# A two-block network on one core: VectorE combines probabilities before it makes the low half of turned ones, with a new order of scores, of the attention's end and of the stage ends

## Chip, core and metric

The kernel runs on one core of a Trainium2 chip. The metric is the device time of one launch in microseconds, lower is better. Times are medians of several runs. One further run was taken with the hardware profiler, and all rows below are of that run.

## What is computed

Two blocks of two layers each, on 512 tokens of 1024 features, with 256 context tokens in the first layer, all in float32. The first block is a modulated network: per layer a feed-forward stage, a mixing stage and a second feed-forward stage, each behind an RMS norm whose shift, scale and gate come from a product of the condition with `w_mod`. Layer 0 mixes with a differential attention, layer 1 with a Fourier transform:

```python
mx = ada_params(c, w_mod[i], b_mod[i])                       # 9 vectors: shift, scale, gate of three stages
x = x + 0.5 * mx[2] * swiglu(modulate(rms_norm(x, norm_g[i, 0]), mx[0], mx[1]), ffn1_w_gu[i], ffn1_w_d[i])
...
s = jnp.einsum('bqhcd,bkhcd->bhcqk', q, k)                   # 8 heads, c = 2 halves of 64, 512 queries, 768 keys
p = jax.nn.softmax(s * (1.0 / math.sqrt(HEAD_DIM)), axis=-1)
a = p[:, :, 0] - lam * p[:, :, 1]
o = jnp.einsum('bhqk,bkhe->bqhe', a, v)                      # then an RMS norm per head and the product with w_o
...
x = x + mx[5] * fourier_mix(hx, fourier_w[f])                # layer 1 in place of the attention
```

The second block (per layer a mixer of four parts, a layer norm, a feed-forward stage with a convolution of width 3, a layer norm) works on the 512 tokens:

```python
mix = jnp.concatenate([o_a, o_b, o_c, o_d], axis=-1) @ w_out[l]
h = layer_norm(DEEPNORM_ALPHA * h + mix, ln_mix_g[l], ln_mix_b[l])
f = (jax.nn.silu(up[..., :D_FF]) * up[..., D_FF:]) @ ffn_w_down[l]
h = layer_norm(DEEPNORM_ALPHA * h + f, ln_ffn_g[l], ln_ffn_b[l])
```

## The kernel before, in words

**Layout and products.** Activations lie feature-major: 128 features on the partitions, tokens along the row, so X is eight tiles X(0) to X(7) of 128 x 512 (Y, the context, eight of 128 x 256). Every float32 factor is split into a high part, rounded to the format that TensorE multiplies, and a low part, the rest. A product is three matmuls: high by high, low by high, high by low. HH and HL are the halves of the normed input, AH and AL those of the inner activations.

**Weights.** They come as a stream of blocks of 128 x 1024, each with 8 units of 128 x 128, in the order in which TensorE uses them. SyncE loads a block into one of 4 RAW buffers; ScalarE casts it to WH (L933); VectorE makes WL = RAW − WH (L1436, in the mixer's blocks POOL does, L2108); there are 4 buffers of WH and WL. Some blocks of the stream are "T" blocks, parts of `w_mod`: VectorE multiplies them with the condition (L1463). The table `upto[name]` says up to which block an engine may work once the tile `name` lies in its order, and `stream(upto[name])` (L1427 on VectorE, L924 on ScalarE, L2099 on POOL) does what is pending up to there.

**Orders.** Each engine has its own program, written by hand, in which instructions wait for semaphores. So an instruction that waits holds up everything behind it on its engine. TensorE's products go through `lin` (L341), which takes PSUM banks in turn (`take`) or a named one (`hold`); two banks are kept for statistics and spreads.

**Stages.** f00 (feed-forward on 768 columns, three parts), at (attention), f01 and f10 (feed-forward), fo (Fourier), f11 (feed-forward), then in the second block m0, c0, m1, c1 and the end. In a feed-forward part a loop over f makes the gate and up tiles, and a loop over m makes the eight tiles of the down projection. For each m, VectorE calls `stream(upto["d", st, p, m])` and then evicts tile m into X(m) (L1570); ScalarE streams and then squares X(m) (L957); POOL adds the squares (L2147). Then comes the norm of the next stage: TensorE sums columns (`stat`), VectorE reduces (L1489, L1497), POOL takes the inverse root (L2126), TensorE spreads it over the partitions (`spread`), VectorE multiplies X (L1529), ScalarE scales and casts to HH, VectorE makes HL (L1539), and the first product starts. The second block does the like with a layer norm, where L1792 makes centred X(7). Ahead of the norms of at and fo, each engine's main program also calls `stream(upto["before at"])` and `stream(upto["before fo"])`.

**Attention.** 32 steps n = 4h + qt, for head h and quarter qt of the queries. In a step TensorE computes the scores of step n (banks 0 to 2; two row halves of 64 rows, c=0 and c=1, with keys that straddle bank 1), values of an earlier pair, and the turning of the combined probabilities of step n−1 (L408, bank 3). Beside that, head H = h+1 is made ready: in qt 0 the projection of k, with the turned values of v at its k=4 (L504, L507); in qt 1 the statistics of k and the projection of q; in qt 2 the statistics of q, the context part of v, the spread for the keys (`key_spread`) and `out_stat` of the finished head; in qt 3 `out_spread` and the projection of v. For H = 7 alone the projection of v stood in qt 2.

On VectorE a step is: `row_max(n)` (L1657), `p_split(n-1)` (L1640, the low half of the turned probabilities, which waits for ScalarE's copy of them, L1082), `combine(n)` (L1665 to L1670: reciprocals of the sums and the difference of the two softmaxes), and then the work of the quarter, with rotations, splits (L1609 is that of q) and streams. On ScalarE it is evictions, the exponentials of step n (L1101, two with their sums), the high half of the turned probabilities of n−1, and the work of the quarter.

In the last four steps there is no next head. There, TensorE makes the first part (heads 0 to 5) of the tiles of the output product `wo`, all in bank 5: tiles (0, 1), (2, 3), (4, 5) and (6,) in steps 28 to 31, tile 7 behind the loop, each evicted by `early_output` (L1676). Heads 6 and 7 follow for all eight tiles, and L1676 evicts them into X. The halves of the outputs of heads 0 to 5 (`o_split`, L1652 on VectorE, L1087 on ScalarE) were made at the end of step 27.

## Time and profile before

| | us |
|---|---|
| median of 3 runs | 3763.3 (3761.55 to 3763.44) |
| the profiled run | 3762.93 |
| its span | 3761.1 |
| TensorE busy | 3517.3 |
| VectorE busy | 1910.1 |
| ScalarE busy | 1269.8 |
| POOL busy | 364.9 |

The mean granted clock of TensorE over the span was 0.962. The busy time of TensorE is the union of its matmuls, and loads of weights overlap it. In the timeline a row tells start, duration, engine, line, operation, tiles, and in brackets how long the engine was idle ahead of it and which instruction ended that.

### The profile page before, as it was taken

Reading aid. Unit: us, or ns where it says so; the run is one execution under the profiler, and the core shown is the slowest. Engines: PE = TensorE matmul, PEld = TensorE weight load, DVE = VectorE, ACT = ScalarE, POOL = GpSimd, SP = SyncE. Lnnn points to the kernel's source line nnn. Section 1 sums busy time; section 2 is a strip of 40 time slices with the busy share of each in tenths; the row PEclk is TensorE's granted clock in tenths of the full one; section 3 lists DMA queues with packets and bytes.
Section 4 is the critical chain, followed back from the end, with each engine's and each line's share of the span. In section 5 each row is a group of like instructions: output and inputs, shape, how many; then the busy total and the mean of one; then the engine's idle time right before and its main releaser. Section 6 shows DMA issues by size and latency. Waiting matters only on the chain.

```text
span 3761.1 us, 40465 instructions
## 1 busy us (share of the span) xinstructions
PE 3517.3 (94%) x17064; PEld 2897.9 (77%) x17064; DVE 1910.1 (51%) x2662; ACT 1269.8 (34%) x1779; POOL 364.9 (10%) x216
## 2 busy tenths in 40 slices
PE   2999999899978999899999999989999998999998
PEld 2888887777767888788877888766788877678887
DVE  8434333566546454545344333486564648656464
ACT  4322122444434222322243222324342433444242
POOL 3311001111101000000000000320100033010001
PEclk9999999999989999999999999889999999989998
DMA  5423232011114454445222222210222322012221
GB/s 191 140 84 121 89 127 79 29 34 34 34 51 157 140 185 133 153 142 177 95 73 83 97 95 96 81 63 6 68 96 95 100 74 80 6 51 96 100 96 56
DMA packets 95798, 348.83 MB, mean 93 GB/s; under 512 B 10624, under 2 KB 11136, under 8 KB 95104
## 3 DMA queue, kind: packets, MB, share of 16 engines
q1 hardware_dynamic: 94320, 343.06, 27.5%
q10 hardware_dynamic: 1296, 3.18, 0.2%
q8 instruction: 134, 2.20, 0.2%
q14 instruction: 48, 0.39, 0.0%
HBM read 344.10 MB, written 2.10 MB: 92 GB/s over the span
## 4 chain that ended last, share of the span: by engine, by line
PE 84%; DVE 9%; ACT 4%; POOL 1%; issue 1%; DMA 0%; SPq 0%; ACTq 0%; DVEq 0%; POOLq 0%
PE PS L336 83%; DVE CAC L1840 2%; ACT G L1101 1%; DVE ST L1657 1%; PE PS L408 1%; DVE SCR L1463 1%; DVE WL L1436 1%; POOL SM L2126 1%; DVE PTL L1640 1%; DVE X L1812 0%; ACT HH L984 0%; ACT G L972 0%; ACT PTH L1082 0%; ACT WH L933 0%; DVE ST L1931 0%
## 5 line engine op out<-in xcount | busy, mean ns | idle before, releaser
L336 PE MATMUL PS<-HH,WH 128*128 128x512 f32 (+1 forms) x3120 | 1195.8, 383 | 53.8 <-DVE HL L1539 20.4
L336 PE MATMUL PS<-HL,WH 128*128 128x512 f32 (+1 forms) x3120 | 1178.0, 378 | 0.0
L336 PE MATMUL PS<-HH,WL 128*128 128x512 f32 (+1 forms) x3120 | 1174.6, 376 | 0.0
L1436 DVE TENSOR_TENSOR WL<-RAW,WH 128x1024 fp32r<-128x1024 f32 x462 | 575.6, 1246 | 1158.4 <-ACT WH L933 1158.3
L933 ACT ACTIVATE WH<-RAW 128x1024 fp32r<-128x1024 f32 x496 | 524.6, 1058 | 1316.6 <-PE PS L336 1306.0
L336 PEld LDWEIGHTS PS<-HH,WH 128*128 128x128 f32 x3120 | 595.7, 191 | 172.1 <-DVE HL L1539 22.8
L336 PEld LDWEIGHTS PS<-HL,WH 128*128 128x128 f32 x3120 | 596.0, 191 | 110.3 <-issue 5.8
L336 PEld LDWEIGHTS PS<-HH,WL 128*128 128x128 f32 x3120 | 593.8, 190 | 108.8
L336 PE MATMUL PS<-AH,WH 128*128 128x512 f32 x1392 | 525.1, 377 | 0.0
L336 PE MATMUL PS<-AL,WH 128*128 128x512 f32 x1392 | 524.8, 377 | 0.0
L336 PE MATMUL PS<-AH,WL 128*128 128x512 f32 x1392 | 523.4, 376 | 0.0
L336 PEld LDWEIGHTS PS<-AH,WH 128*128 128x128 f32 x1392 | 262.4, 189 | 49.1 <-issue 0.3
L336 PEld LDWEIGHTS PS<-AH,WL 128*128 128x128 f32 x1392 | 261.8, 188 | 48.6
L336 PEld LDWEIGHTS PS<-AL,WH 128*128 128x128 f32 x1392 | 262.2, 188 | 47.3
L1463 DVE CUSTOM_DVE_ANT_0 RAW<-RAW,PTF 128x1024 f32<-128x1024 f32 x128 | 154.2, 1238 | 26.6 <-POOL PTF L2119 26.6
L2170 POOL TENSOR_TENSOR ACC<-ACC,X 128x512 f32<-128x512 f32 x25 | 32.3, 1291 | 1268.1 <-DVE X L2059 691.2
L2147 POOL TENSOR_TENSOR ACC<-ACC,G 128x512 f32<-128x512 f32 (+1 forms) x30 | 42.8, 1428 | 1128.1 <-ACT G L957 827.3
L1007 ACT ACTIVATE AH<-G 128x512 fp32r<-128x512 f32 (+1 forms) x88 | 60.4, 686 | 210.1 <-DVE G L1553 210.1
L2126 POOL TENSOR_TENSOR SM<-SM,MH 128x4 f32<-128x4 f32 (+3 forms) x42 | 64.4, 1536 | 507.5 <-DVE SM L1497 507.3
L1840 DVE SCALAR_TENSOR_TENSOR CAC<-CIN,VB,CAC 128x512 f32<-128x512 f32 x120 | 107.2, 940 | 0.9
L1556 DVE TENSOR_TENSOR AL<-G,AH 128x512 fp32r<-128x512 f32 (+1 forms) x88 | 71.1, 808 | 66.2 <-ACT AH L1007 66.2
L2119 POOL TENSOR_TENSOR PTF<-RAW,PTF 128x1024 f32<-128x1024 f32 x28 | 79.0, 2821 | 220.3 <-ACT PTF L941 113.2
(277 smaller groups left out, 3279.8 us busy)
## 6 DMA issues: line engine op xcount, KB each, us to landing
RAW<-wst SPq DMA_DIRECT2D x640, 512.0 KB, 3.4
X<-xT SPq DMA_DIRECT2D x1, 2048.0 KB, 12.4
out<-X SPq DMA_DIRECT2D x8, 256.0 KB, 2.0
PTF<-cb SPq DMA_DIRECT2D x1, 1024.0 KB, 5.0
Y<-yT SPq DMA_DIRECT2D x1, 1024.0 KB, 7.3
PTF<-cb ACTq DMA_DIRECT2D x1, 1024.0 KB, 4.9
HM<-sg ACTq DMA_DIRECT2D x4, 256.0 KB, 3.7
ROPE<-rope SPq DMA_DIRECT2D x1, 512.0 KB, 4.3
```

The lines of the kernel that those rows point to most:

```text
L336: return e.matmul(o, l, r, start=start, stop=stop)
L408: m = e.transpose(bk[:, t * 128:(t + 1) * 128], src[:, t * 128:(t + 1) * 128], ident)
L933: e.activation(split_block(b)[0], raw_block(s), ACT.Copy).then_inc(*did("act_done", ("whi", b)))
L1007: e.activation(aview(f - f0, N)[0], s, ACT.Copy).then_inc(*did("act_done", ("ahi", st, f)))
L1101: e.activation(G(use), bank["s", n][:, c * 768:(c + 1) * 768], ACT.Exp, bias=s8[:, 2 + c:3 + c], scale=sm(("q", h), 24 + qt * 2 + c, 1), a ...
L1436: e.tensor_tensor(lo, raw_block(s), f32(hi), ALU.subtract).then_inc(*did("dve_done", ("wlo", b)))
L1463: e.tensor_tensor_reduce(dst, raw, CB[:, 0:1024], 1.0, 0.0, ALU.mult, ALU.add, mcol(l, ch, k, 0)).then_inc(*did("dve_done", ("gx", l, j)))
L1556: e.tensor_tensor(lo, s, f32(hi), ALU.subtract).then_inc(*did("dve_done", ("a", st, f), ("gdone", use)))
L1840: e.scalar_tensor_tensor(out=CA[i], in0=AP[i][:, k:k + 512], scalar=v2(f"caw{l}", i * 31 + k), in1=CA[i], op0=ALU.mult, op1=ALU.add).then_ ...
L2119: e.tensor_tensor((PROD, SCR[3])[p], raw_block(s), CB[:, 1024:2048], ALU.mult).then_inc(*did("pool_done", ("gprod", l, j)))
L2126: e.tensor_tensor(sm(name, b, n), sm(name, a, n), MH[:, 0:n], ALU.pow).then_inc(*did("pool_done", ("rs", name)))
L2147: e.tensor_tensor(ACC[:, 0:N], ACC[:, 0:N], G(use, N), ALU.add).then_inc(*did("pool_done", ("acc", up, m), ("gdone", use)))
```

## The change

- On VectorE a step of the attention runs `combine(n)` ahead of `p_split(n-1)`.
- The twelve matmuls of a step's scores go in an order in which the two row halves alternate.
- The projection of v of the last head moves from qt 2 to qt 3, where it is for the other heads.
- The splits of the outputs of heads 0 to 5 move from the end of step 27 into step 28 (three ahead of `combine(28)` on VectorE, three behind the split of v). The early tiles become (0,), (1, 2), (3, 4), (5,), with 6 and 7 behind the loop; `out_stat(7)` goes ahead of the last products, seven of which run in banks of their own, with the spread among them (`lin`'s `between` is now keyed by k and tile).
- At the ends of stages VectorE evicts X(m) first and streams then. For the last tile, m = 7, it does not stream; the pending blocks are done by `part(rest, n)`, at most n at a time: one ahead of the statistics, two behind them, and one at each turn of the norm's loop from k = 3. The table `LAST` names how far. ScalarE and POOL take squares and sums ahead of the stream.
- f00 places three T blocks in place of two from f = 18 on.

The diff, cut to its core. The parts left out do the same as those shown: ScalarE's order in fo, VectorE's eviction ahead of the stream in fo, no stream ahead of the last tile in the mixer's output and in the convolution's down projection, POOL's sums ahead of its stream.

```diff
@@ -44,6 +44,11 @@
+LAST = {"f00": "start", "at": ("d", "f00", 2, 7), "f01": ("wo", 7, 6), "f10": ("d", "f01", 1, 7), "fo": ("d", "f10", 1, 7),
+        "f11": ("fw", 7), "m0": ("d", "f11", 1, 7), "c0": ("w2", 0, 7), "m1": ("cd", 0, 1, 7), "c1": ("w2", 1, 7)}
+EARLY = ((0,), (1, 2), (3, 4), (5,))
 KS = (2, 3, 4, 5, 6, 0, 1, 7)
@@ -346,9 +351,9 @@
             for k, (hi, lo, step, rows) in enumerate(xs):
-                if k in between:
-                    between[k]()
-                for (name, units, N), (bk, prior) in zip(tiles, taken):
+                for i, ((name, units, N), (bk, prior)) in enumerate(zip(tiles, taken)):
+                    if (k, i) in between:
+                        between[k, i]()
                     uh, ul, b, last = unit(units[k])
@@ -442,7 +447,7 @@
                         lin(tiles(f)[1:2], xs)
-                    modulation(nmod)
+                    modulation(nmod + (st == "f00" and f >= 18))
                 axs = [(*aview(f - f0, N), ("a", st, f), 128) for f in range(f0, f0 + nf)]
@@ -519,17 +524,28 @@
                 K = [[a[c * 64:c * 64 + 64, 512:1280] for a in QKV[h % 2]] for c in range(2)]
-                for i, (a, b) in enumerate(((0, 0), (0, 1), (1, 0))):
-                    m = mm(o[:, 512:768], Q[0][a], K[0][b][:, 512:768], i == 0, i == 2)
-                    if i == 2:
-                        m.then_inc(*did("pe_done", ("s bank 1", n)))
-                    mm(o[:, 1024:1536], Q[1][a], K[1][b][:, 256:768], i == 0, i == 2)
-                for i, (a, b) in enumerate(((0, 0), (0, 1), (1, 0))):
-                    m = mm(o[:, 0:512], Q[0][a], K[0][b][:, 0:512], i == 0, i == 2)
-                    if i == 2:
-                        m.then_inc(*did("pe_done", ("s first", n)))
-                    q.wait_ge("s bank 1", n)
-                    m = mm(o[:, 768:1024], Q[1][a], K[1][b][:, 0:256], i == 0, i == 2)
+                pairs = ((0, 0), (0, 1), (1, 0))
+                def half(c, wide, i):
+                    keys = ((512, 768), (0, 512)) if c == 0 else ((0, 256), (256, 768))
+                    k0, k1 = keys[wide]
+                    return mm(o[:, c * 768 + k0:c * 768 + k1], Q[c][pairs[i][0]], K[c][pairs[i][1]][:, k0:k1], i == 0, i == 2)
+                half(1, 1, 0)
+                half(0, 0, 0)
+                half(0, 0, 1)
+                half(1, 1, 1)
+                half(0, 0, 2).then_inc(*did("pe_done", ("s bank 1", n)))
+                half(0, 1, 0)
+                half(1, 1, 2)
+                half(0, 1, 1)
+                q.wait_ge("s bank 1", n)
+                half(1, 0, 0)
+                half(1, 0, 1)
+                half(0, 1, 2).then_inc(*did("pe_done", ("s first", n)))
+                m = half(1, 0, 2)
                 m.then_inc(*did("pe_done", ("tile", ("s", n))))
@@ -593,33 +609,27 @@
                             out_stat(h - 1)
-                        if H == 7:
-                            project(("v", H), v, 0, NX, 5)
                     if qt == 3:
...
                             out_spread(h - 1)
-                        if H < 7:
-                            project(("v", H), v, 0, NX, 5)
+                        project(("v", H), v, 0, NX, 5)
                 else:
...
                         out_stat(6)
-                    for m in ((0, 1), (2, 3), (4, 5), (6,))[qt]:
+                    for m in EARLY[qt]:
                         lin([output(m, 0, 6)], oxs(0, 6), [5])
-                        if m == 4:
+                        if m == 3:
                             out_spread(6)
             turn_p(31)
+            lin([output(6, 0, 6)], oxs(0, 6), [5])
+            values(7, 1)
             lin([output(7, 0, 6)], oxs(0, 6), [5])
-            values(7, 1)
-            def last():
-                out_stat(7)
-                out_spread(7, ("attention done",))
-            lin([output(m, 6, 8) for m in range(6)], oxs(6, 8), [0, 1, 2, 3, 4, 5], {1: last})
-            for m in (6, 7):
-                lin([output(m, 6, 8)], oxs(6, 8), [m - 6])
+            out_stat(7)
+            lin([output(m, 6, 8) for m in range(7)], oxs(6, 8), [0, 1, 2, 3, 4, 5, 7],
+                {(0, 3): lambda: out_spread(7, ("attention done",))})
+            lin([output(7, 6, 8)], oxs(6, 8), [6])
@@ -1006,12 +1016,12 @@
                 for m in range(8):
-                    stream(upto["d", st, p, m])
                     if p == len(parts) - 1:
...
                             total("m0", m)
+                    stream(upto["d", st, p, m])
@@ -1141,25 +1151,27 @@
                         stream(upto["v2", H])
-                    if n == 27:
-                        for i in range(6):
-                            o_split(i)
                 else:
                     if qt == 0:
+                        for i in range(3):
+                            o_split(i)
                         v_split(7)
+                        for i in range(3, 6):
+                            o_split(i)
                         stream(upto["v", 7])
-                    for m in ((0, 1), (2, 3), (4, 5), (6,))[qt]:
+                    for m in EARLY[qt]:
                         stream(upto["wo", m, 0])
+            o_split(6)
             p_split(31)
-            o_split(6)
+            stream(upto["wo", 6, 0])
             head_out(7)
...
             for m in range(8):
+                square("at", m)
                 stream(upto["wo", m, 6])
-                square("at", m)
             q.wait_ge("cond2 in")
@@ -1438,6 +1450,10 @@
+        def part(to, n):
+            stream(min(to, pos + n))
@@ -1518,10 +1534,15 @@
             N = NT if wide(up) else NX
+            rest = upto[LAST[st]]
+            part(rest, 1)
             stat(st, 2, N // 128, 1.0 / 1024, 1e-6)
+            part(rest, 2)
             bk = bank["sp", st]
...
             for k in range(10):
+                if k >= 3:
+                    part(rest, 1)
                 if k < 8:
@@ -1574,6 +1594,8 @@
                         i.then_inc(*did("dve_done", ("free", ("d", st, p, m)), ("y", st, m) if last else ("xp", st, p, m)))
+                    if not last or m < 7:
+                        stream(upto["d", st, p, m])
                     if st == "f11" and last and m == 6:
@@ -1703,9 +1725,12 @@
                     stat(("q", H), 1, 8, 1.0 / 64, 1e-6)
+                if n == 28:
+                    for i in range(3):
+                        o_split(i)
+                combine(n)
                 if n:
                     p_split(n - 1)
-                combine(n)
                 if H < 8:
@@ -1725,29 +1750,30 @@
                         stream(upto["v2", H])
-                    if n == 27:
-                        for i in range(6):
-                            o_split(i)
                 else:
...
                         v_split(7)
+                        for i in range(3, 6):
+                            o_split(i)
                         stream(upto["v", 7])
...
                         stat(("o", 6), 1, 4, 1.0 / 128, 1e-6)
-                    for m in ((0, 1), (2, 3), (4, 5), (6,))[qt]:
+                    for m in EARLY[qt]:
                         early_output(m)
-                        if m == 4:
+                        if m == 3:
                             o_scale(6)
+            o_split(6)
             p_split(31)
-            o_split(6)
+            early_output(6)
             early_output(7)
...
             for m in range(8):
-                stream(upto["wo", m, 6])
                 q.wait_ge("x0", m)
                 output(m, 6, [("x", "at", m)])
+                if m < 7:
+                    stream(upto["wo", m, 6])
@@ -1790,6 +1817,8 @@
             e.tensor_tensor(X(7), X(7), bank["sp", name][:, :], ALU.subtract).then_inc(*did("dve_done", ("cx", st, 7), ("free", ("sp", name))))
+            if st != "end":
+                part(upto[LAST[st]], 1)
             q.wait_ge("stat", a)
@@ -1805,6 +1834,8 @@
             db, bk = bank["sp", a], bank["sp", b]
+            if st != "end":
+                part(upto[LAST[st]], 1)
@@ -1825,6 +1856,7 @@
                     e.tensor_tensor(lo, X(k - 2), f32(hi), ALU.subtract).then_inc(*did("dve_done", ("h", st, k - 2)))
+                    part(upto[LAST[st]], 1)
```

## Rows read from the trace of the kernel before

**Rows 1.** The page, busy time, share of the span and instructions of each engine.
```profile
PE 3517.3 (94%) x17064; PEld 2897.9 (77%) x17064; DVE 1910.1 (51%) x2662; ACT 1269.8 (34%) x1779; POOL 364.9 (10%) x216
```

**Rows 2.** Windows, the first stretch (us, each engine busy, clock, DMA share, GB/s).
```profile
2.00:76.00 74.00, 8.18 (x36) 7.83 (x36) 62.76 (x75) 23.50 (x43) 32.55 (x12) 1.00 0.68 242
```

**Rows 3.** Waits of TensorE, whole span (line waited for: us, times, longest us).
```profile
PE PS L504 <- DVE PTL L1640: 10.7, 6, 6.3
```

**Rows 4.** Timeline, VectorE, end of f01 (start, us, instruction, idle before).
```profile
1511.82 1.23 DVE L1436 TENSOR_TENSOR WL<-RAW,WH 128x1024 fp32r<-128x1024 f32 x1 [4.21 <-ACT WH L933]
...
1518.02 0.75 DVE L1570 SCALAR_TENSOR_TENSOR X<-PS,MOD,X 128x512 f32<-128x512 f32 x1
1521.45 0.17 DVE L1489 TENSOR_REDUCE SM<-PS 128x4 f32<-128x8 f32 x1 [2.68 <-PE PS L336]
```

**Rows 5.** Timeline of ScalarE in the same stretch.
```profile
1510.73 1.06 ACT L933 ACTIVATE WH<-RAW 128x1024 fp32r<-128x1024 f32 x1 [4.38 <-PE PS L336]
```

**Rows 6.** Timeline, the ends of f00 (VectorE) and m0 (TensorE).
```profile
647.01 0.17 DVE L1489 TENSOR_REDUCE SM<-PS 128x6 f32<-128x12 f32 x1 [3.07 <-PE PS L336]
...
2691.50 1.05 PE L336 MATMUL PS<-CST,X 128*128 128x1 f32 x8 [0.42 <-DVE X L1792]
```

**Rows 7.** Timeline, step 8 of the attention, ScalarE and VectorE.
```profile
891.04 0.20 ACT L1101 ACTIVATION_READ_ACCUMULATOR G<-PS,ST,SM 128x1 f32 x1
...
891.97 0.96 DVE L1640 TENSOR_TENSOR PTL<-PS,PTH 128x768 fp32r<-128x768 f32 x1 [2.83 <-ACT PTH L1082]
892.85 0.15 DVE L1665 RECIPROCAL ST<-ST 128x2 f32<-128x2 f32 x1
...
893.76 1.02 DVE L1670 SCALAR_TENSOR_TENSOR G<-G,ST 128x768 f32<-128x768 f32 x1
```

**Rows 8.** Timeline, TensorE, steps 8 to 10.
```profile
885.58 0.50 PE L336 MATMUL PS<-QKV 64*128 64x256 f32 x2
...
887.05 0.87 PE L408 MATMUL PS<-CST,G 128*128 128x128 f32 x6
...
892.99 0.66 PE L504 MATMUL PS<-CST,ACC 128*128 128x128 f32 x4 [0.87 <-DVE PTL L1640]
...
920.04 1.05 PE L336 MATMUL PS<-CST,OSQ 128*128 128x1 f32 x8 [0.84 <-DVE Y L1593]
```

**Rows 9.** Timeline, TensorE, other steps and the attention's end.
```profile
741.53 0.79 PE L336 MATMUL PS<-QKV 64*128 64x256 f32 x2 [3.08 <-DVE QKV L1609]
...
790.22 0.51 PE L336 MATMUL PS<-QKV 64*128 64x256 f32 x2 [0.86 <-DVE QKV L1609]
...
980.95 0.50 PE L336 MATMUL PS<-QKV 64*128 64x256 f32 x2
...
1037.02 0.50 PE L336 MATMUL PS<-QKV 64*128 64x256 f32 x2 [4.42 <-DVE QKV L1609]
...
1046.87 0.90 PE L504 MATMUL PS<-CST,ACC 128*128 128x128 f32 x3 [6.33 <-DVE PTL L1640]
...
1059.07 0.51 PE L336 MATMUL PS<-QKV 64*128 64x256 f32 x2
...
1070.12 0.50 PE L336 MATMUL PS<-HH,WH 128*128 128x512 f32 x1 [2.39 <-DVE X L1676]
...
1074.44 0.50 PE L336 MATMUL PS<-QKV 64*128 64x256 f32 x2
...
1149.20 0.80 PE L336 MATMUL PS<-HH,WH 128*128 128x512 f32 x1 [3.01 <-DVE HL L1539]
```

**Rows 10.** Timeline, VectorE and POOL there.
```profile
1037.48 3.69 DVE L1652 TENSOR_TENSOR HL<-OF,HH 128x512 fp32r<-128x512 f32 x6
...
1129.79 9.15 POOL L2147 TENSOR_TENSOR ACC<-ACC,G 128x512 f32<-128x512 f32 x6 [10.75 <-ACT G L957]
```

**Rows 11.** Windows, a stretch after a head's waits, and a wait in step 29.
```profile
873.80:877.10 3.30, 3.30 (x18) 2.51 (x15) 2.46 (x5) 1.12 (x2) 1.01 (x1) 0.50 0.47 159
1068.00:1070.10 2.10, 0.00 (x0) 0.00 (x0) 2.06 (x3) 0.00 (x0) 0.00 (x0) 1.00 0.01 4
```

## What I expect before the change is run

> **What bounds the kernel now.** I read the page's busy times first: TensorE is busy for 3517.3 of 3761.1 us, VectorE for half of them [rows 1]. A change that leaves the products alone can therefore win only TensorE's idle time, about 244 us less what the overlap of matmuls hides. Then I took the waits of TensorE, which say who ended them, and looked up each place in the timeline. Some 66 us of the idle time lie in the first 76, where TensorE does 8.18 us of work and the change touches nothing [rows 2]. The rest sits in two kinds of places: the ends of the stages, and the attention. The longest wait that the attention's new order touches is that of the turned values for the low half of the turned probabilities: 10.7 us, one of 6.33 and five of 0.87, as the steps n=8, 12, 16, 20 and 24 repeat one pattern [rows 3].
>
> The sum is made against the profiled execution: 3762.93 us, with a span of 3761.1, so 1.8 us lie around the span; it is 0.4 us under the median of the runs.
>
> **Stage ends.** After the last tile of a down projection VectorE waits for the high half of the block whose buffer has just come free, makes its low half, and evicts X(7) only then; the square, its column sums, the statistics and the norm follow in line.
> - f01 to f10 is the dearest. The low half at 1511.82 (1.23) and four T blocks stand ahead of X(7), which runs at 1518.02, and the statistics follow at 1521.45 [rows 4]; the blocks took (1518.02 − 1513.05) / 4 = 1.24 each. The tile itself ended at 1510.65, just ahead of the high half at 1510.73, which takes 1.06 [rows 5]. After the change X(7) runs at 1510.7. What is late next is its own chain, 1521.45 − 1518.02 = 3.43 us, so 1514.15; `part(rest, 1)` puts one low half (1.23) beside the square, with its high half now behind the square, and I allow 0.2 for it: 1514.35, or −7.1 us. The second low half and the first T lie beside rsqrt and spread; the other three T go one by one into the norm's loop, 1.24 a turn beside TensorE's products. If that cover is gone they cost 3.7 back. Bounds −7.3 to −3.4.
> - f00 to the attention: the low half leaves X(7)'s path, but main's own `stream(upto["before at"])` still puts it ahead of the statistics. X, Y and their squares now come first (evictions from 640.55 to 641.7, squares to 642.4), high half to 643.4, low half to 644.6; the column sums end at about the same time. Statistics at 644.5 in place of 647.01 [rows 6]: −2.5, bounds −2.5 to −1.2.
> - f10 to fo: main streams two blocks there, and both low halves (2 × 1.23) now stand behind X(7) but still ahead of the statistics: 0, bounds −1 to +1.2.
> - fo to f11: the one pending low half of 1.23 moves from ahead of X(7) to beside the square: −1.2. f11 to m0: low halves are POOL's there and its sums are let past; another chain (centring) ends last: 0, bounds −1 to +2.5, a POOL low half.
> - m0 to c0 and m1 to c1: the 0.42 us ahead of the column sums of X(7) goes [rows 6]: −0.5 each. c0 to m1: 0.
>
> Sum of the stage ends −11.8. The four T blocks that f00 makes earlier cost nothing as long as VectorE is half idle there [rows 1]; without that cover 4 × 1.24 = 5.0.
>
> **Attention, the order on VectorE.** In step 8, exp ends at 891.24, the low half of the turned probabilities starts at 891.97, waiting for ScalarE's copy, and ends at 892.93; then combining runs from 892.85 to 894.78 [rows 7]. With combining first it starts at 891.28, takes 1.85 to the next operation (they overlap by 0.08), and the low half ends at 894.1, 1.16 us later. VectorE as a whole gains the 0.7 us for which it stood; TensorE does not, because the turned values wait for the low half: 0.87 becomes 2.0 [rows 8]. In the third step of a head the key's spread waits 1.1 longer too, but the 0.84 us that out_stat waits for VectorE behind it goes in return. Against that, each step's scores: 885.58 to 887.05 is 1.47 us for 2304 columns in each row half [rows 8]. The interleaved order still lets the second half wait for the first in bank 1, so I take −0.1 a step, with bounds 0 and −0.29 (the nearest row of dense columns: 18 matmuls of 512 columns in 4.3 us, so 0.24 for 512, hence 1.08 for 2304, and 0.1 is left as fill) [rows 9]. A head: +1.16 + 0.1 − 0.4 = +0.85. By the rule of the Trainium skill, "TensorEngine Tiling (Array Packing)", Gotcha 1: PSUM Pressure, different row tiles cannot use one PSUM bank at the same time, and software must order them; by it the wait on bank 1 stays and the small value holds, while columns alone would give −0.29 and 32 × 0.19 = 6 us more.
>
> - Steps 0 to 8: the splits of q end the two waits of 3.08 and 0.86 [rows 9]. VectorE reaches them 0.85 earlier for each step whose copy it no longer awaits: 3.08 becomes about 1.4, 0.86 goes; +0.3 for the key's spread. −2.4.
> - Steps 8 to 24, four heads: 4 × 0.85 = +3.4.
> - Steps 24 to 28: 56.07 (980.95 to 1037.02) stand against 95.37 / 2 = 47.69 for the heads before (885.58 to 980.95) [rows 8, 9]. The surplus of 8.4 is the projection of v that was made a step too early, so that the last step has nothing beside softmax and waits 4.42 at 1037.02, and waits at its old place. With v back in the fourth step it goes, less 0.85 for the other order: −7.5, bounds −8.4 to −4.4.
> - Step 28 (22.05, 1037.02 to 1059.07) has one early tile fewer. One is 1074.44 − 1070.12 = 4.32 [rows 9]; it is not won, as it comes back later, where other waits take it up. The turned values of the last head wait now behind three splits of the output (0.62 each) and combining: 1046.87 becomes about 1.6 later [rows 9, 10]. With the wait ahead of the second tile gone too: −3.25, bounds −4 to 0.
> - Step 29 (15.37): its two tiles start without the 2.39 us wait for the eviction, but part of that comes back between them: −0.8.
> - Step 30 to the first product of f01 (74.76, 1074.44 to 1149.20): one tile more, whose 4.3 us fit into the waits between the last values, the last statistics and the spread. The end is still set by six sums of POOL, 9.15 us [rows 10], and by the low half that stands between X(0) and X(1): −1.3, bounds −4 to +4.3.
>
> Sum of the attention: −2.4 + 3.4 − 7.5 − 3.25 − 0.8 − 1.3 = −11.85.
>
> **The sum.** −11.8 − 11.85 = −23.6; 3762.93 − 23.6 = 3739.3, and against the runs' median 3739.5.
>
> **The rivals.**
> - A, the clock. Ahead of one stretch of every head, waits of about 0.5 to 1 us are followed by 3.30 us at a granted 0.50, which is 1.2 of 2.4 GHz; half of it, 1.65, is lost [rows 11]. If the waits of 2.0 us before the turned values bring another such stretch in each of five heads, 8.3 us go: 3747.8. For it: such stretches stand behind gaps. Against: a gap of 2.1 us in step 29 was passed at 1.00 [rows 11]. Chance 0.2.
> - B, the scores reach 0.29 a step or the tail of the attention fills better: 6 us more, 3733. The bank's wait speaks against it. Chance 0.12.
> - C, slower. Evicting before streaming makes the low half of the next block later by an eviction at each tile end of a down projection, 63 ends that are not last. If TensorE then finds no low half, each costs up to 1.06 + 1.23 = 2.3 us [rows 4, 5]. From 10 such stalls nothing is won; 20 of them give 3739.5 + 46 = 3785. Against it: four buffers, two of which are full at a tile's end, some 13 units of 0.72 [rows 9], 9 us of cover against 3 needed. Chance 0.05.
> - D, the change doesn't do what it says: a T block or another stream still stands ahead of X(7) between f01 and f10, where 7.1 of the sum lie: 3746.6. The code shows no such call on VectorE there. Chance 0.06.
>
> **How the numbers follow.** Forecast 0.57, its own range 3733 to 3746 by the bounds above; A 0.2, B 0.12, D 0.06, C 0.05. For 8 in 10 the range reaches from B's lower side, 3729, to A with a lost term, 3753. What a measurement can tell from no change is 0.2%, 7.5 us: faster means under 3755.8. The forecast, A, B and D lie under it, though A with two more terms lost (f01 to f10's T blocks, step 28) would not: 0.09 within. Faster 0.86, same 0.09, slower 0.05.
>
> **What would show it.** In the profile after: X(7) right behind the tile between f01 and f10 and the statistics 3.7 us after the tile; the waits for the turned values grown to 2.0 in five heads; a step 24 to 28 of about 48.5; scores of 1.37; six sums of POOL still ahead of f01. Wrong would be the forecast if the granted clock falls behind the longer waits, if VectorE's order holds up the spread of keys by more than out_stat gives back, or if waits for WL appear inside down projections.

## The result, and the profile after

The changed kernel takes 3752.4 us at the median of 20 runs (3750.0 to 3762.0), against 3766.4 for the kernel before in 20 runs. The medians differ by 14.0 us. The ratio, taken of the means, is 0.997, with an interval of 0.9963 to 0.9977, and that is 11 us. 23.6 us were forecast, so the time lies just inside the range, but the gain is about half of the forecast. The times fall into two groups, 14 runs from 3750.0 to 3756.1 and 6 from 3759.8 to 3762.0; the profile below is of the upper group (3761.02 us, span 3759.2, only 1.9 under the span before).

The page's busy times of the kernel after, beside [rows 1]: TensorE's work is the same.

```profile
PE 3515.1 (94%) x17064; PEld 2907.5 (77%) x17064; DVE 1924.6 (51%) x2662; ACT 1266.3 (34%) x1779; POOL 373.2 (10%) x216
```

The forecast was a sum over stretches, so the table compares stretch by stretch, between starts that both traces show (scores of a step; statistics at a stage's end). The second profile is another execution of the same changed kernel (span 3753.4).

| stretch | forecast | this profile | second profile |
|---|---|---|---|
| start to scores 0 | −2.5 | −2.4 | −2.2 |
| scores 0 to 8 | −2.4 | +4.5 | −0.6 |
| scores 8 to 24 | +3.4 | +13.2 | +14.4 |
| scores 24 to 28 | −7.5 | −3.6 | −5.1 |
| step 28 | −3.25 | −3.9 | −3.6 |
| step 29 | −0.8 | −0.9 | −0.9 |
| scores 30 to f01's statistics | −1.3 | −1.7 | −3.2 |
| f01's to f10's statistics | −7.1 | −6.8 | −7.6 |
| to fo's statistics | 0 | +0.6 | +0.3 |
| to f11's statistics | −1.2 | +0.7 | +0.7 |
| from there to the end | −1.0 | −1.7 | −0.1 |
| sum | −23.6 | −1.9 | −7.7 |

Timeline of TensorE after, the steps that answer to [rows 8] and [rows 9]. What [rows 7], [rows 8] and the prediction call step 8 is step 16 (from 885.58); step 8 of the kernel before starts at 790.22 [rows 9]. The steps repeat from head to head, so no term of the sum changes by it.

```profile
698.37 0.50 PE L341 MATMUL PS<-QKV 64*128 64x512 f32 x2
...
792.30 0.50 PE L341 MATMUL PS<-QKV 64*128 64x512 f32 x2
...
800.70 0.66 PE L509 MATMUL PS<-CST,ACC 128*128 128x128 f32 x4 [1.98 <-DVE PTL L1662]
...
828.75 2.93 PE L341 MATMUL PS<-CST,Y 128*128 128x128 f32 x12 [2.55 <-DVE PTL L1662]
831.47 1.21 PE L341 MATMUL PS<-CST,OSQ 128*128 128x1 f32 x8
832.61 0.50 PE L341 MATMUL PS<-QKV 64*128 64x512 f32 x2
...
996.28 0.50 PE L341 MATMUL PS<-QKV 64*128 64x512 f32 x2
...
1048.74 0.50 PE L341 MATMUL PS<-QKV 64*128 64x512 f32 x2
...
1060.16 1.12 PE L509 MATMUL PS<-CST,ACC 128*128 128x128 f32 x4 [9.20 <-DVE PTL L1662]
...
1066.92 0.50 PE L341 MATMUL PS<-QKV 64*128 64x512 f32 x2
...
1081.42 0.50 PE L341 MATMUL PS<-QKV 64*128 64x512 f32 x2
```

Step 8 runs from 792.30 to 807.25. The wait of the turned values is 1.98 us, where I had 2.0. In step 28 they start 11.42 us into the step, 1.57 later than before, where I had 1.6; their wait is 9.20 in place of 6.33, with one tile less ahead of it. But at 828.75 the key's spread has waited 2.55 us, not 1.56 (0.46 + 1.1), and behind it out_stat at 831.47 waits no more. The waits of TensorE that the low half ended, summed over the span, against 10.7 us in [rows 3] for the first row:

```profile
PE PS L509 <- DVE PTL L1662: 21.1, 7, 9.2
...
PE PS L341 <- DVE PTL L1662: 17.8, 7, 2.5
...
PE PS L341 <- DVE WL L1448: 1.7, 1, 1.7
```

L509 is the turned values (six of 1.98 and one of 9.20), L341 behind PTL the key's spread, seven times 2.5. The third row is one wait for a low half of weights, 1.7 us, to which I come below.

The windows of three steps after (us, busy times of the engines, clock, DMA share, GB/s), with step 8, step 20 and step 26:

```profile
792.30:807.25 14.95, 12.97 (x73) 10.98 (x72) 6.75 (x9) 5.11 (x8) 0.00 (x0) 0.89 0.10 33
948.39:961.77 13.38, 11.40 (x73) 9.73 (x72) 6.75 (x9) 5.11 (x8) 0.00 (x0) 1.00 0.02 3
1023.34:1036.48 13.14, 10.60 (x74) 9.62 (x74) 10.34 (x15) 5.28 (x9) 2.93 (x2) 0.88 0.15 45
```

Steps 8 and 20 do the same work, with the same wait of 1.98 us. In step 20 the granted clock stays at 1.00 and it takes 13.38 us; in step 8 the mean is 0.89, because a stretch behind the wait runs at the lower level, 1.2 of 2.4 GHz (0.50 from 802.0 to 804.3), and it takes 14.95. So a fall costs 1.57 us, and it comes in five of the six first steps of this execution (n = 4, 8, 12, 16, 24), in four of six in the second profile. That is rival A. The third row is a third step with a fall behind its wait of 2.55 us; step 22, which kept its clock, took 11.71 us.

**Why the key's spread waits 2.55 us.** Timeline of VectorE and of POOL after, in step 10:

```profile
825.09 1.15 DVE L1689 TENSOR_TENSOR ST<-ST,LM 128x1 f32<-128x1 f32 x1
...
826.81 1.02 DVE L1692 SCALAR_TENSOR_TENSOR G<-G,ST 128x768 f32<-128x768 f32 x1
827.74 0.95 DVE L1662 TENSOR_TENSOR PTL<-PS,PTH 128x768 fp32r<-128x768 f32 x1
```

```profile
824.92 1.30 POOL L2171 TENSOR_TENSOR Y<-Y,ROPE 128x512 f32<-128x512 f32 x1 [0.37 <-ACT G L1111]
```

The small multiplication in combining, 128 x 1 from two operands in SBUF, took 1.15 us, from 825.09 to 826.24 (1.12 to 1.15 in all seven third steps). POOL multiplied q by the cosine from 824.92 to 826.22. In the kernel before the same places look like this (VectorE, POOL), and the view of that source line gives its durations over all 32 steps (ns, shortest, median, longest):

```profile
821.21 0.96 DVE L1640 TENSOR_TENSOR PTL<-PS,PTH 128x768 fp32r<-128x768 f32 x1 [2.75 <-ACT PTH L1082]
...
822.27 0.16 DVE L1667 TENSOR_TENSOR ST<-ST,LM 128x1 f32<-128x1 f32 x1
```

```profile
820.49 1.29 POOL L2137 TENSOR_TENSOR Y<-Y,ROPE 128x512 f32<-128x512 f32 x1 [0.32 <-ACT G L1101]
```

```profile
L1667 DVE TENSOR_TENSOR ST<-ST,LM x32: 158/160/163, 706.7 to 1101.7; 128x1 f32<-128x1 f32 x32
```

There VectorE made the low half beside POOL's multiplication, with one operand from PSUM, in 0.96 us, and the small multiplication came behind it and never took more than 0.163. My sum moved the low half behind combining by combining's own length, and did not ask what POOL did during the combining at its new place.

The Trainium skill, "SBUF — State Buffer", section Who interferes with whom, says that a VectorE instruction with two SBUF inputs contends with a GpSimd instruction that reads SBUF, and that one with at most one SBUF input outside certain modes does not. The trace agrees in both parts: 1.15 us for the one, and 0.96 for the low half beside POOL, as in step 16 without POOL [rows 7].

### The profile page after: what moved, and what is told of

Its sections match the earlier page's. It is cut to its first block, busy times and chain, and to the rows that moved or that the text cites. A ratio compares the mean times of both kernels' runs of the same rounds, so it can differ in the third digit from the quotient of the medians.

```text
span 3759.2 us, 40478 instructions
## 1 busy us (share of the span) xinstructions
PE 3515.1 (94%) x17064; PEld 2907.5 (77%) x17064; DVE 1924.6 (51%) x2662; ACT 1266.3 (34%) x1779; POOL 373.2 (10%) x216
## 4 chain that ended last, share of the span: by engine, by line
PE 86%; DVE 9%; ACT 3%; POOL 1%; issue 1%; DMA 0%; SPq 0%; ACTq 0%; DVEq 0%; POOLq 0%
PE PS L341 84%; DVE CAC L1872 2%; ACT G L1111 1%; PE PS L413 1%; DVE ST L1679 1%; DVE SCR L1479 1%; POOL SM L2160 1%; DVE WL L1448 1%; DVE X L1843 0%; ACT HH L994 0%; DVE PTL L1662 0%; ACT G L982 0%; DVE ST L1963 0%; ACT WH L943 0%; DVE SCR L1471 0%
## 5 line engine op out<-in xcount | busy, mean ns | idle before, releaser
L341 PE MATMUL PS<-HH,WH 128*128 128x512 f32 (+1 forms) x3120 | 1196.1, 383 | 47.9 <-DVE HL L1560 21.9
L341 PE MATMUL PS<-HL,WH 128*128 128x512 f32 (+1 forms) x3120 | 1179.6, 378 | 0.0
L341 PE MATMUL PS<-HH,WL 128*128 128x512 f32 (+1 forms) x3120 | 1176.4, 377 | 0.0
L341 PEld LDWEIGHTS PS<-HH,WH 128*128 128x128 f32 x3120 | 597.1, 191 | 164.6 <-DVE HL L1560 24.6
L341 PEld LDWEIGHTS PS<-HL,WH 128*128 128x128 f32 x3120 | 596.7, 191 | 110.4 <-issue 5.5
L341 PEld LDWEIGHTS PS<-HH,WL 128*128 128x128 f32 x3120 | 595.2, 191 | 109.0
L341 PE MATMUL PS<-AH,WH 128*128 128x512 f32 x1392 | 525.3, 377 | 1.7 <-DVE WL L1448 1.7
L341 PE MATMUL PS<-AL,WH 128*128 128x512 f32 x1392 | 524.9, 377 | 0.0
L341 PE MATMUL PS<-AH,WL 128*128 128x512 f32 x1392 | 523.5, 376 | 0.0
L341 PEld LDWEIGHTS PS<-AH,WH 128*128 128x128 f32 x1392 | 262.5, 189 | 51.0 <-DVE WL L1448 2.1
L341 PEld LDWEIGHTS PS<-AH,WL 128*128 128x128 f32 x1392 | 261.9, 188 | 48.6
L341 PEld LDWEIGHTS PS<-AL,WH 128*128 128x128 f32 x1392 | 262.2, 188 | 47.5
L1590 DVE SCALAR_TENSOR_TENSOR X<-PS,MOD,X 128x512 f32<-128x512 f32 x72 | 54.1, 751 | 300.7 <-PE PS L341 300.7
```

The costliest lines, as they stand in the source:

```text
L341: return e.matmul(o, l, r, start=start, stop=stop)
L1590: i = e.scalar_tensor_tensor(out=X(m), in0=d[:, 0:512], scalar=mcol(l, ch, m, 0), in1=X(m), op0=ALU.mult, op1=ALU.add)
```

## The experiments

**The order on VectorE, undone.** First the changed kernel once more, for its two groups of times:

> The changed kernel as it is. Its times fall into two groups, about 3750 and about 3761 us, and the profile in hand is of the slower group, with a mean clock of 0.962. Theory 'gaps' (combining first makes the waits of TensorE ahead of the turned values 2.0 us and ahead of the key's spread 2.55 us, and the clock falls behind the first of these or not): a profile of the faster group has the same waits, but no 3.3 us at half clock behind 2.0 us waits in the first steps of heads 2 to 6, so those steps take about 13.3 in place of 14.95 us. Rival (the groups have to do with the second block or with the weight stream): the first steps take 14.95 us in both groups.

Measured: 3757.1 at the median of 12 runs (3750.1 to 3766.6), 0.9977 (0.9966 to 0.9987). The profiled execution took 3755.2. The runs of this chip fill the space between the two groups. The first steps take 13.38 and 13.39 us twice and 14.94 to 14.97 four times, at the same waits, and step 20, which kept its clock in the first profile, lost it here. So the fall is not tied to a place; it comes or not from one execution to the next. The rival is not out: in the second block the stretch between two statistics takes 19.4 us in the first profile (from 2527.94, clock 0.68) and 16.6 in the second (from 2520.97, clock 0.81).

```diff
+                if n:
+                    p_split(n - 1)
                 if n == 28:
...
                 combine(n)
-                if n:
-                    p_split(n - 1)
```

> The changed kernel with VectorE's low half of the turned probabilities ahead of combining again, in all steps; the rest of the change stays. Theory 'gaps': the waits go back to 0.87 and 0.46 us (with 0.84 behind the latter), steps 8 to 24 take 4 x 47.3 = 189 in place of 204 us, and the splits of q wait again (3.1 and 0.9 us) in the first two heads: 3736 to 3740 us, one group of times. Rival (the interleaved scores or the new stage ends bring the loss): 3750 to 3761 as the changed kernel.

Measured: 3734.2 (3729.6 to 3735.1), 0.991 (0.9897 to 0.9923). Steps 8 to 24 take 187.8 in place of 204.0 us. Windows of steps 8, 10 and 11:

```profile
788.57:800.81 12.24, 11.41 (x74) 9.73 (x74) 6.91 (x10) 5.11 (x8) 0.00 (x0) 1.00 0.02 3
812.87:823.54 10.67, 9.40 (x73) 8.23 (x72) 7.59 (x14) 4.88 (x8) 2.93 (x2) 1.00 0.16 50
823.54:835.71 12.17, 12.17 (x70) 10.57 (x70) 8.41 (x13) 4.39 (x8) 1.01 (x1) 0.86 0.14 44
```

Step 8 is 12.24 at a clock of 1.00, step 10 10.67. So combining first is what eats the gain: without it the rest of the change brings 33 us (3.4 of them in step 28, where the low half now comes ahead of the splits of the output, 14.74 us). Step 8 was 12.39 before, and the 0.15 between is what the new order of scores brings.

```diff
+                combine(n)
                 if n:
                     p_split(n - 1)
-                combine(n)
```

(in the kernel before)

> The kernel before with nothing changed but combining ahead of the low half. Theory 'gaps': two groups, steps 8 to 24 take 196 to 206 in place of 190.7 us; 3768 to 3780 us. My prediction's price (+0.85 a head with the scores, 1.25 without, less 2.4 at the start): 3767. Rival (the loss is from the other edits): 3763.

Measured: 3786.5 (3772.9 to 3792.8), 1.005 (1.0032 to 1.0067), 20 us slower; the upper end of my numbers was passed by 6. Steps 8 to 24 take 208.5 us. Windows of steps 8 and 10: the same two signs without any other edit.

```profile
796.18:811.27 15.09, 13.08 (x74) 10.88 (x73) 6.75 (x9) 5.11 (x8) 0.00 (x0) 0.89 0.11 34
823.49:836.80 13.31, 10.76 (x74) 9.55 (x73) 10.30 (x15) 4.87 (x8) 2.94 (x2) 0.87 0.16 46
```

**Which step pays.** Now combining goes first only where nothing waits for the low half, in odd steps:

```diff
+                if n and not qt % 2:
+                    p_split(n - 1)
                 if n == 28:
...
                 combine(n)
-                if n:
+                if qt % 2:
                     p_split(n - 1)
```

> The changed kernel with combining first only in odd steps (second and fourth of each head), where no turned values and no key's spread wait for the low half; the even steps, 28 and 30 among them, make the low half first. Theory 'gaps': like the kernel with the low half first everywhere, less about 1 to 2 us for the splits of q in the first two heads: 3734 to 3738 us. Rival: 3750 to 3761.

Measured: 3726.7 (3724.4 to 3728.2), 0.9893 (0.9879 to 0.9907), better than expected: in step 3 VectorE reaches the split of q earlier and in step 29 the tile's eviction (14.51 in place of 16.84 us with the low half first), without a price in the others. From here one even step at a time:

```diff
-                if n and not qt % 2:
+                late = qt % 2 == 1 or (qt == 0 and n < 28)
+                if n and not late:
                     p_split(n - 1)
...
-                if qt % 2:
+                if n and late:
                     p_split(n - 1)
```

> Base: the kernel that combines first in odd steps only, 3727 us, first steps of a head 12.23 us. Here the first step of each head (n = 4 to 24) combines first as well; only the turned values of v wait longer. If the longer wait and the clock behind it are the loss: wait 1.98 us, first steps 13.4 us where the clock stays and 14.95 where it falls, 3733 (never falls) to 3743 us (falls each time). If the wait costs only its own length, as I predicted: 3733. If it is hidden: 3727.

Measured: 3741.1 (3732.8 to 3745.0), 0.9936 (0.9918 to 0.9953): within the range for a wait with falls of the clock behind it. The windows of two first steps (8 and 20) show the two levels again:

```profile
782.84:797.82 14.98, 13.00 (x72) 11.12 (x72) 7.29 (x10) 4.86 (x8) 0.00 (x0) 0.89 0.07 21
931.52:944.91 13.39, 11.40 (x73) 9.74 (x72) 6.76 (x9) 5.11 (x8) 0.00 (x0) 1.00 0.02 3
```

The wait's own length is 13.39 − 12.22 = 1.17 us, my 1.16. The fall is 1.59 more.

```diff
-                late = qt % 2 == 1 or (qt == 0 and n < 28)
+                late = qt % 2 == 1 or (qt == 2 and n < 28)
```

> Base: the kernel that combines first in odd steps only, 3727 us, third steps 10.67 and fourth steps 11.1 to 12.2 us. Here the third step of each head (n = 2 to 26) combines first as well; only the key's spread waits longer. By the changed kernel's trace: wait 2.55 us, third steps 13.1 to 13.3 us, the 0.84 us behind them gone, fourth steps 10.7: +1 to +2 a head, 3733 to 3741 us. By my prediction (1.1 longer, 0.84 back): 3728.

Measured: 3743.1 (3742.0 to 3745.8), 0.9939 (0.9923 to 0.9954), beyond my upper end by 2. Step by step, against the profile of the kernel with odd steps alone: the six first steps of `first_step_too` take 12.8 us more in sum, the third and fourth steps here 11.7 more, and step 28 of the changed kernel 3.6 more (18.2 in place of 14.6). That is 28 us, and the changed kernel stands 26 to 30 above the one with odd steps alone, so nothing else is needed to explain the loss. The medians give 14.3 and 16.4 for the first two prices, 34 in all, which is too much; in the profile here 3.9 us are a fall in step 1 (15.28 in place of 11.34), which the edit doesn't touch.

**POOL beside the combining.** The last experiment, with one wait on POOL:

```diff
+                q.wait_ge("pc", 4 * h + 2)
                 by_cos(("q", h + 1), QS)
```

> As the kernel whose third steps combine first as well, but POOL's multiplication of q by the cosine waits for the combining of that step, so that the two do not run at the same time. If the small multiplication in combining takes 1.15 in place of 0.16 us because POOL's runs beside it, it takes 0.16 here and the key's spread waits 1.55 us: about 1 us a head less, 3727 to 3734 us. If the 1.15 us have another cause: no difference to the kernel without the wait.

Measured: 3716.0 (3712.3 to 3718.1), 0.9862 (0.9845 to 0.988). Below the expected range by 11 us: I had not foreseen that the falls in the fourth steps would go too (below). The timeline of VectorE and of POOL in step 10, and the waits of TensorE:

```profile
811.62 0.16 DVE L1689 TENSOR_TENSOR ST<-ST,LM 128x1 f32<-128x1 f32 x1
...
813.28 0.95 DVE L1662 TENSOR_TENSOR PTL<-PS,PTH 128x768 fp32r<-128x768 f32 x1
```

```profile
813.45 1.27 POOL L2174 TENSOR_TENSOR Y<-Y,ROPE 128x512 f32<-128x512 f32 x1 [2.36 <-DVE G L1692]
```

```profile
PE PS L341 <- DVE PTL L1662: 11.0, 7, 1.6
PE PS L509 <- DVE PTL L1662: 10.0, 7, 5.0
```

The small multiplication takes 0.16 us, the low half has POOL's multiplication beside it and takes 0.95, and the key's spread waits 1.6 at most. Only the wait on POOL was added, and the median fell by 27 us. Of the 24.8 us between the two profiles, 18.6 lie in the third and fourth steps: 7 of shorter waits, and the rest of falls that stay away. Another 4.0 are the fall in step 1, which only the profile without the wait has.

The same line in the changed kernel, with nothing else:

> The changed kernel with one line more: POOL's multiplication of q by the cosine waits for the combining of the third step. If that multiplication beside VectorE is what lengthened the wait of the key's spread from the 1.6 us that I had worked out to 2.55, it is 1.56 here in all seven heads, the third steps take 10.7 in place of 13.2 us (the clock stays), and only the turned values' waits of 1.98 us and step 28 remain of the loss: 3730 to 3742 us. If the clock falls behind the turned values alone and the rest is untouched: 3743 to 3750.

Measured: 3735.2 (3730.3 to 3740.7), 0.9917 (0.9905 to 0.9929), which is 17 to 22 us under the changed kernel, more than twice the seven microseconds by which its seven spreads wait less. Windows of steps 10, 11, 12 and 8:

```profile
809.56:820.28 10.72, 9.16 (x75) 8.18 (x74) 8.35 (x14) 4.88 (x8) 2.91 (x2) 1.00 0.15 50
820.28:831.01 10.73, 10.73 (x70) 9.19 (x70) 7.66 (x13) 4.39 (x8) 1.01 (x1) 1.00 0.14 50
831.01:845.96 14.95, 12.97 (x75) 10.99 (x74) 6.91 (x10) 5.11 (x8) 0.00 (x0) 0.89 0.11 35
784.08:797.46 13.38, 11.40 (x73) 9.72 (x72) 6.90 (x10) 5.12 (x8) 0.00 (x0) 1.00 0.03 3
```

Third and fourth steps take 10.72 and 10.73 at a clock of 1.00 in six heads, and the clock stays in the first pair too (9.93 and 11.13). In the kernel with odd steps alone, waits of 0.42 and 0.84 us, with the spread between them, stand in the third step of six heads. These are its fourth steps 11 and 15:

```profile
819.71:831.90 12.19, 12.19 (x69) 10.69 (x69) 8.56 (x13) 4.39 (x8) 1.01 (x1) 0.86 0.13 44
866.86:877.94 11.08, 10.81 (x69) 9.20 (x68) 8.01 (x13) 4.62 (x9) 1.01 (x1) 1.00 0.14 47
```

Four of the six are like the first row and two like the second. So the longer single wait of 1.56 us left the clock alone in every head, and behind the two short ones that it replaced the clock fell in four heads of six, for 1.1 us each; the other 0.3 is a wait for the split of q, which is gone as well. Step 12 (14.95, 0.89) and step 8 (13.38, 1.00) show that the turned values' wait of 1.98 us keeps its price.

**The projection of v alone.**

```diff
-                        if H == 7:
-                            project(("v", H), v, 0, NX, 5)
                     if qt == 3:
...
-                        if H < 7:
-                            project(("v", H), v, 0, NX, 5)
+                        project(("v", H), v, 0, NX, 5)
```

> The kernel before, with the projection of v of the last head in the fourth step as for the other heads, and nothing else. My prediction's term, without the 0.85 for the other order: the four steps from n = 24 take 47.7 in place of 56.07 us, 8.4 less, 3755 to 3758 us. Rival (the wait only moves to step 28, whose softmax is not ahead any more): 3763 to 3766.

Measured: 3761.0 (3758.6 to 3763.4), 0.9989 (0.9979 to 0.9998). The start of the scores of steps 24 and 28:

```profile
981.42 0.51 PE L336 MATMUL PS<-QKV 64*128 64x256 f32 x2
...
1029.15 0.50 PE L336 MATMUL PS<-QKV 64*128 64x256 f32 x2
```

47.73 us, as expected, 8.3 less than in [rows 9]. The whole lies between the two ranges that I had given. Step 28 gives 0.9 back. Of the rest the profile shows 3.7 us in step 1, where the clock fell at a wait that the edit doesn't touch (15.17 in place of 11.44); so the total says only that the term is there, and not its size.

**The low half ahead of the statistics.** On the fastest kernel, `third_step_pool_late`:

```diff
-            part(rest, 1)
+            behind = st in ("f01", "f10", "f11")
+            part(rest, 0 if behind else 1)
             stat(st, 2, N // 128, 1.0 / 1024, 1e-6)
+            if behind:
+                q.wait_ge("rs", st)
             part(rest, 2)
...
             for m in range(8):
+                if m < 7:
+                    stream(upto["fw", m])
                 q.wait_ge("tile", ("fw", m))
...
-                if m < 7:
-                    stream(upto["fw", m])
```

(ScalarE streams ahead of its square in fo as well, m = 7 excepted.)

> Base: third_step_pool_late, 3716 us. At the ends of f01, fo and of the attention the one low half goes behind the statistics and POOL's inverse root in place of ahead of them, and in the Fourier stage VectorE and ScalarE stream first again, but not for the last tile. If the low half ahead of the statistics holds them up by the 1.0 us that the trace shows from the end of the column sums, and a low half beside the inverse root makes that 1.93 in place of 1.02 us: f01 to f10 1.5 to 1.9 us less, fo to f11 1.0 less, and the 1.68 us wait for a low half in the Fourier stage goes: 3711 to 3713 us. If the low halves are then late for the norm's multiplications: 3716 or more.

Measured: 3716.5 (3711.3 to 3719.1), 0.9863 (0.9848 to 0.9879), no difference, as in the last sentence of the expectation. By stretch, fo's to f11's statistics went from 123.35 to 120.55 us, as expected for both edits there; f01's to f10's only from 371.69 to 371.10. The TensorE rows at the end of f01:

```profile
1478.81 1.05 PE L341 MATMUL PS<-CST,G 128*128 128x1 f32 x8 [0.78 <-ACT G L967]
1481.42 1.16 PE L341 MATMUL PS<-CST,SM 128*128 128x128 f32 x8 [1.56 <-POOL SM L2168]
1486.74 0.77 PE L341 MATMUL PS<-HH,WH 128*128 128x512 f32 x1 [4.16 <-DVE HL L1565]
```

POOL's inverse root takes 1.02 us here, with the low half behind it, in place of 1.92. The spread waits 1.56 us for POOL, where the changed kernel waits 3.44, but the first product 4.16 in place of 3.11, as the low halves now lie ahead of the norm's multiplications. In this execution the clock fell in step 1 (15.11 in place of 11.32 us), which is more than the gain; whether 2 to 3 us remain of it stays open.

## Why the forecast was right or wrong

- **The stage ends: right in their mechanism, off by 2 in one stage.** From f01 to f10 the stretch was −6.8 and −7.6 for a forecast −7.1. The timeline of VectorE at that end, of fo's end, and of the Fourier stage's first tile, against [rows 4]:

```profile
1516.33 0.75 DVE L1590 SCALAR_TENSOR_TENSOR X<-PS,MOD,X 128x512 f32<-128x512 f32 x1 [3.55 <-PE PS L341]
1518.78 1.22 DVE L1448 TENSOR_TENSOR WL<-RAW,WH 128x1024 fp32r<-128x1024 f32 x1 [1.70 <-ACT WH L943]
1519.92 0.16 DVE L1505 TENSOR_REDUCE SM<-PS 128x4 f32<-128x8 f32 x1
...
1987.52 0.75 DVE L1797 SCALAR_TENSOR_TENSOR X<-PS,MOD,X 128x512 f32<-128x512 f32 x1 [16.74 <-PE PS L341]
1989.92 3.50 DVE L1448 TENSOR_TENSOR WL<-RAW,WH 128x1024 fp32r<-128x1024 f32 x3 [1.65 <-ACT WH L943]
...
2013.33 0.75 DVE L1797 SCALAR_TENSOR_TENSOR X<-PS,MOD,X 128x512 f32<-128x512 f32 x1 [1.51 <-PE PS L341]
2015.78 1.23 DVE L1448 TENSOR_TENSOR WL<-RAW,WH 128x1024 fp32r<-128x1024 f32 x1 [1.70 <-ACT WH L943]
2016.93 0.16 DVE L1505 TENSOR_REDUCE SM<-PS 128x4 f32<-128x8 f32 x1
```

X(7) runs at 1516.33, right behind the tile, and the statistics 3.6 us later; rival D is out. The low half at 1518.78 ends just as the statistics start: `part(rest, 1)` sets their time, as I had allowed. What I had not seen is POOL's inverse root behind it, with a low half from two SBUF operands beside it:

```profile
1520.36 1.92 POOL L2160 TENSOR_TENSOR SM<-SM,MH 128x4 f32<-128x4 f32 x1 [8.67 <-DVE SM L1513]
...
1894.00 1.02 POOL L2160 TENSOR_TENSOR SM<-SM,MH 128x4 f32<-128x4 f32 x1 [9.81 <-DVE SM L1513]
```

It took 1.92 us in the first row; in the second, at the end of f10, where no low half lies beside it, 1.02. These 0.9 us are more than the +0.6 in the next line of the table. In the Fourier stage the term of −1.2 was there (3.6 us from X(7) to the statistics, as at f01's end), but evicting first there made three low halves late, from 1989.92, and TensorE waited 1.68 us for one. That is rival C, once in the kernel and not in the down projections.

- **The projection of v, step 28, step 29 and the tail: right.** −8.3 alone, −3.9 and −3.6 for −3.25, −0.9 for −0.8; the six sums of POOL still set the end (TensorE waits 9.0 us for them, 7.3 before).
- **The scores: right in kind, small in size.** −0.15 a step in place of −0.1, 1.6 us more over the 32 steps.
- **The heads: wrong, in two steps.** The first is the sentence "In the third step of a head the key's spread waits 1.1 longer too, but the 0.84 us that out_stat waits for VectorE behind it goes in return". It waits 2.09 longer, as combining now runs while POOL reads SBUF; 1.0 x 7 = 7 us, and a fall of the clock behind it in six of seven heads, in both profiles. (The sum also entered 1.1 − 0.84 = 0.26 as 0.1.) The second is the choice of the forecast over rival A. I priced the waits by their length, and put the clock aside at 0.2 because one gap of 2.1 us had been passed at full clock [rows 11]. The trace before had shown falls behind much shorter waits, though not in every head, as the prediction has it: of the fourth steps 7 to 23, four of five have one. So this one gap was no evidence that longer waits pass. A's 1.65 a fall was nearly right for the first steps (1.57 measured), and falls came in four to five of the six: 6 to 8 us. In the fourth steps before, a fall had cost only 0.46 us (12.25 in place of 11.79 in step 7), as step 7 ended in a wait of 0.86 for the split of q [rows 9] and the others had none.

Of the 21.7 us between forecast and first profile these two give 7 and 7.8. Another 3.9 are a fall in step 1, behind a wait of 4.13 us that the change left nearly as it was (4.17): step 1 took 15.34 us at 0.61 in the one profile and 11.37 at 0.85 in the other. 2.5 come from the Fourier stage and the inverse root. That is 21.2; the rest is made of smaller terms of both signs, among them falls behind the key's spread in place of those that the fourth steps had before.

## What to carry to other kernels

When an operation moves in time on one engine, look at what every other engine does at its new place, above all VectorE operations with two SBUF operands against POOL, and not only at who waits for it. Put the operation that someone waits for first; let the one that nobody waits for use the time in which the engine stood: combining first is worth 7 us in odd steps and loses 14 in the first steps of the heads; in the third steps it loses 16 with POOL beside it and gains 11 with POOL behind it (medians of four to six runs; by the steps of the profiles the last three are 13, 12 and 7). And price a wait of a dense engine by its length plus a fall of the clock, with a chance for each, when the trace already shows falls behind shorter ones; a wait that would come later anyway can hide part of the fall. The version with combining first in all but the first steps and with POOL's multiplication behind it is faster than both kernels: 3716 us, 0.9862 of before (0.9845 to 0.988).

## What the runs showed of the hardware that I had not expected

- A multiplication of 128 x 1 on VectorE took 1.15 us in place of 0.16 while POOL multiplied 128 x 512 in SBUF, and POOL's inverse root of 128 x 4 took 1.92 in place of 1.02 beside a VectorE subtraction of 128 x 1024 with both operands in SBUF. Either engine can be the one that waits.
- The granted clock fell behind the same wait of 1.98 us in some steps and not in others of one execution, for 1.57 us each time; behind one wait of 1.56 us in no head, and behind two of 0.42 and 0.84 us, with 1.6 us of work between them, in four of six. Length alone doesn't order these; the runs don't say what does.
